# Summing the gathered v rows in four 32-token products per tile, two tiles at every second slot

### Which function is being tuned?

```python
def block(args):                      # tb: 128 tokens, ib: their 128 indices each, gb: their gates
    tb, ib, gb = args
    a = jax.nn.gelu(jnp.einsum('tkd,td->tk', jnp.take(u_tab, ib, axis=0), tb))
    return jnp.einsum('tk,tkd->td', gb * a, jnp.take(v_tab, ib, axis=0))
```

### What was edited?

The `v` rows of the sample tiles are gathered in another order. A gathered tile no longer holds one expert slot of 128 tokens but four expert slots of 32 tokens. Its indices and weights are therefore rearranged: TensorE multiplies the index parts (once per 32 slots) and the weights (once per head of 16) with columns of the identity, 16 tiny products each time, into the PSUM bank `swap`; VectorE takes the indices and ScalarE the weights from there. Instead of one 128x128 diagonal per slot, VectorE builds eight 128x32 matrices in one instruction. TensorE adds a `v` tile with four products of 32 output partitions and 256 columns each, each in another group of 32 output partitions, so that the sum of a tile lies rotated by column quarter; VectorE undoes that when it adds the output, in 14 instructions per tile in place of 8. TensorE takes two `v` tiles at every second slot instead of one at each, and there are 7 buffers for `v` rows instead of 6. Cut to its core:

```diff
-ROWS_V = 6
+ROWS_V = 7
+QUADS = 4
+TOKENS = P // QUADS
+YW = D // QUADS
+DIAGS = 24
+HALF_HEAD = TOPK // 2
...
+def index_slot(group):
+
+    return piece_slot(group, PARTS - 1) + (1 if group == 2 else 3)
+
+
+def weight_slot(head):
+
+    return TOPK * head + W_LAG
+
+
+INDEX_SLOTS = {index_slot(group): group for group in range(STILES * GROUPS)}
+WEIGHT_SLOTS = {weight_slot(head): head for head in range(STILES * PH)}
...
+        stacked = sb("stacked", [P, TOKENS])
+        w_v = sb("w_v", [P, 2, TOPK])
...
-        diag = view(E_AT + SCRATCH, TOPK, P)
-        y_tok = view(E_AT + SCRATCH + TOPK * P, D)
+        diag = view(E_AT + SCRATCH, DIAGS, TOKENS)
+        idx_v = view(E_AT + SCRATCH + DIAGS * TOKENS, 2, EXPERTS).bitcast(U32)
+        LAST_ROW = E_AT + SCRATCH + DIAGS * TOKENS + 2 * EXPERTS
+        y_tok = view(LAST_ROW + D, D)
...
+            def stack(values):
+
+                kinds, width = values.shape[1], values.shape[2] // QUADS
+                for g in range(QUADS):
+                    for n in range(QUADS):
+                        lo = n * TOKENS
+                        to = swap[lo:lo + TOKENS, g * kinds * width:(g + 1) * kinds * width]
+                        mm = pe.matmul(to.rearrange("p (k q) -> p k q", k=kinds), ident[:, g * TOKENS:(g + 1) * TOKENS],
+                                       values.rearrange("p k (q s) -> p k q s", s=QUADS)[:, :, :, n],
+                                       start=True, stop=True)
+                mm.then_inc(swap_full, 1)
+
+            def stack_indices(t, group):
+                swap_turn(t, ("idx", group))
+                pe.wait_ge(idx_ready, GROUPS * t + group + 1)
+                stack(scratch_of(t).best_i)
+
+            def stack_weights(l, t, h):
+                swap_turn(t, ("w", h))
+                pe.wait_ge(w_ready, (l * STILES + t % TILES - 1) * PH + h + 1)
+                stack(acts[:, None, h * TOPK:(h + 1) * TOPK])
...
+            def opens(e, part):
+
+                mine = (e + part) % QUADS, part // 2
+                return e < QUADS and all(((f + p) % QUADS, p // 2) != mine
+                                         for f in range(e + 1) for p in range(part if f == e else QUADS))
+
+            def add_rows(l, w):
+                j, e = w // EXPERTS, w % EXPERTS
+                t = tile_of(l, True, j)
+                s, came, _ = V_SLOT[t, e]
+                pe.wait_ge(diag_ready, (l * STILES * EXPERTS + w) // HALF_HEAD + 1)
+                pe.wait_ge(rows_v_in[s], 16 * came)
+                row = v_row_of(t, e)
+                for part in range(QUADS):
+                    to = (e + part) % QUADS * TOKENS
+                    cols = slice(part * YW, (part + 1) * YW)
+                    mm = pe.matmul(y_acc[to:to + TOKENS, cols], diag[:, w % DIAGS, :], row[:, cols],
+                                   start=opens(e, part), stop=e >= EXPERTS - QUADS, skip_group_check=True)
+                mm.then_inc(rows_v_free, 1)
...
+                    if n in INDEX_SLOTS:
+                        stack_indices(tile_of(l, True, INDEX_SLOTS[n] // GROUPS), INDEX_SLOTS[n] % GROUPS)
+                    if n - 2 in WEIGHT_SLOTS:
+                        head = WEIGHT_SLOTS[n - 2]
+                        stack_weights(l, tile_of(l, True, head // PH), head % PH)
                     at_n = n - M_LAG
-                    if at_n >= 0:
+                    if at_n >= 0 and at_n % 2:
                         j, e = at_n // EXPERTS, at_n % EXPERTS
-                        t = tile_of(l, True, j)
-                        s, came, _ = V_SLOT[t, e]
-                        pe.wait_ge(diag_ready, (first + j) * EXPERTS + e + 1)
-                        pe.wait_ge(rows_v_in[s], 16 * came)
-                        for half in range(2):
-                            cols = slice(half * 512, (half + 1) * 512)
-                            mm = pe.matmul(y_acc[:, cols], diag[:, e % TOPK, :], v_row_of(t, e)[:, cols],
-                                           start=e == 0, stop=e == EXPERTS - 1)
-                        mm.then_inc(rows_v_free, 1)
+                        for w in (at_n - 1, at_n):
+                            add_rows(l, w)
...
+                    if n - 3 in WEIGHT_SLOTS:
+                        head = WEIGHT_SLOTS[n - 3]
+                        take_weights(l, head, SWAP[tile_of(l, True, head // PH), ("w", head % PH)])
...
+            def take_weights(l, head, turn):
+
+                act.wait_ge(swap_full, turn + 1)
+                if l or head >= 2:
+                    act.wait_ge(diag_ready, 2 * (l * STILES * PH + head - 1))
+                act.copy(w_v[:, head % 2, :].rearrange("p (q g) -> p g q", g=QUADS),
+                         swap[:, 0:TOPK].rearrange("p (g q) -> p g q", g=QUADS)).then_inc(swap_taken, 1)
...
+                dve.tensor_reduce(stacked[:, :], ident.rearrange("p (s m) -> p m s", s=QUADS), AX.X, ALU.add)
...
+            def take_indices(t, group):
+
+                l, s = t // TILES, scratch_of(t)
+                dve.wait_ge(swap_full, SWAP[t, ("idx", group)] + 1)
+                to = s.best_f[:, 0, :].rearrange("p (q g) -> p g q", g=QUADS)
+                frm = swap[:, 0:2 * PER_GROUP].rearrange("p (g k q) -> p g k q", g=QUADS, k=2)
+                dve.tensor_scalar(to, frm[:, :, 0, :], float(NKEYS), table_base[:, l:l + 1], ALU.mult, ALU.add)
+                dve.drain()
+                dve.tensor_tensor(to, to, frm[:, :, 1, :], ALU.add).then_inc(swap_taken, 1)
+                dve.drain()
+                dve.tensor_copy(idx_v[:, t % 2, group * PER_GROUP:(group + 1) * PER_GROUP], s.best_f[:, 0, :])\
+                    .then_inc(idx_v_ready, 1)
...
+            def weigh(t, h):
+                hs = slice(h * TOPK, (h + 1) * TOPK)
+                head_weights(t, h)
+                dve.tensor_tensor(acts[:, hs], acts[:, hs], g_w[:, t % 2, hs], ALU.mult).then_inc(w_ready, 1)
+
+            def spread_weights(l, head, half):
+
+                t, w = tile_of(l, True, head // PH), TOPK * head + half * HALF_HEAD
+                if half == 0:
+                    dve.wait_ge(swap_taken, SWAP[t, ("w", head % PH)] + 1)
+                if l or w >= DIAGS:
+                    done = l * STILES * EXPERTS + max(w - DIAGS + HALF_HEAD, 0)
+                    dve.wait_ge(rows_v_free, v_done(done))
+                at_d = w % DIAGS
+                dve.tensor_tensor(diag[:, at_d:at_d + HALF_HEAD, :],
+                                  stacked[:, None, :].to_broadcast([P, HALF_HEAD, TOKENS]),
+                                  w_v[:, head % 2, half * HALF_HEAD:(half + 1) * HALF_HEAD, None]
+                                  .to_broadcast([P, HALF_HEAD, TOKENS]), ALU.mult).then_inc(diag_ready, 1)
...
-                    w = n - W_LAG
-                    if 0 <= w < STILES * EXPERTS:
-                        j, e = w // EXPERTS, w % EXPERTS
-                        t = tile_of(l, True, j)
-                        if e % TOPK == 0:
-                            head_weights(t, e // TOPK)
-                        row = first * EXPERTS + w
-                        if w >= TOPK:
-                            before = w - TOPK
-                            dve.wait_ge(rows_v_free, tile_of(l, True) * EXPERTS + before + 1)
-                        dve.tensor_scalar(diag[:, e % TOPK, :], ident, acts[:, e:e + 1], g_w[:, t % 2, e:e + 1],
-                                          ALU.mult, ALU.mult).then_inc(diag_ready, 1)
+                    if n - 2 in INDEX_SLOTS:
+                        group = INDEX_SLOTS[n - 2]
+                        take_indices(tile_of(l, True, group // GROUPS), group % GROUPS)
+                    if n in WEIGHT_SLOTS:
+                        weigh(tile_of(l, True, WEIGHT_SLOTS[n] // PH), WEIGHT_SLOTS[n] % PH)
+                    for half in range(2):
+                        if n - 5 - half * HALF_HEAD in WEIGHT_SLOTS:
+                            spread_weights(l, WEIGHT_SLOTS[n - 5 - half * HALF_HEAD], half)
...
-                add_output(tile_of(l, True, j), half, x_s[:, :, j * P:(j + 1) * P],
-                           [g2_s[:, k:k + 1] for k in range(KC)])
+
+                dve.wait_ge(swap_full, SWAP[tile_of(l, True, j), f"out{half}"] + 1)
+                for k in range(4 * half, 4 * half + 4):
+                    turned_by = k // 2 * TOKENS
+                    for lo, hi, frm in ((0, P - turned_by, turned_by), (P - turned_by, P, 0)):
+                        if lo < hi:
+                            to = x_s[:, k, j * P + lo:j * P + hi]
+                            at_k = k % 4 * P + frm
+                            ins = dve.scalar_tensor_tensor(to, swap[:, at_k:at_k + hi - lo], g2_s[:, k:k + 1], to,
+                                                           ALU.mult, ALU.add)
+                ins.then_inc(swap_taken, 1)
...
+                which = idx_v if t % TILES else idx
+                if t % TILES and e % PER_GROUP == 0:
```

(52 more changed lines are left out.)

### What does the profiler show before the change?

One profiled execution on the slowest core, in us unless ns is written; L12 is line 12 of the kernel. 1 busy time (PEld: TensorE's weight loads), 2 busy tenths in 40 slices (PEclk: granted clock), 3 DMA queues, 4 the chain that ended last, 5 costly groups with the idle time before them and its releaser, 6 DMA issues.

```text
span 4758.7 us, 39557 instructions
## 1 busy us (share of the span) xinstructions
PE 3966.9 (83%) x12079; PEld 2054.7 (43%) x12079; DVE 3162.5 (66%) x7479; ACT 670.5 (14%) x1355; POOL 2551.3 (54%) x2570
## 2 busy tenths in 40 slices
PE   8878887779988888888877898886998897777777
PEld 4544346546544433443433444663654443322223
DVE  0259886686666754665568787758765687776763
ACT  1231350110001000110010206211110101100000
POOL 0005565255656654565556654534655666676774
PEclk9888998889999999989899899998999999999999
DMA  9548789699999999999999886987999999999997
GB/s 286 183 164 322 254 276 366 231 355 398 396 362 366 379 391 382 367 367 387 372 368 369 317 311 214 325 289 269 399 396 364 361 386 359 399 408 386 402 409 294
DMA packets 591362, 1621.66 MB, mean 341 GB/s; under 512 B 52064, under 2 KB 218544, under 8 KB 589874
## 3 DMA queue, kind: packets, MB, share of 16 engines
q0 software_dynamic: 368640, 1342.34, 74.1%
q1 hardware_dynamic: 221938, 276.62, 17.0%
q10 hardware_dynamic: 576, 0.16, 0.0%
HBM read 1616.16 MB, written 2.79 MB: 340 GB/s over the span
## 4 chain that ended last, share of the span: by engine, by line
PE 33%; DMA 32%; DVE 17%; POOL 8%; issue 5%; ACT 2%; DVEq 2%; SPq 1%; PEldq 0%; PEld 0%; ACTq 0%
DMA rows<-in_peer_u_dram,idx 22%; PE ps L1517 10%; PE ps L1036 8%; POOL rows L2437 7%; DVE rows L2321 6%; PE ps L1043 4%; DMA ring<-in_w_in_dram 3%; DMA rows<-in_peer_v_dram,idx 3%; PE ps L1006 2%; DMA work<-in_peer_v_dram,idx 2%; DVE work L2365 2%; PE ps L1291 2%; PE ps L1146 1%; POOL work L2437 1%; SPq L862 1%
## 5 line engine op out<-in xcount | busy, mean ns | idle before, releaser
L2437 POOL DMA_INDIRECT rows<-in_peer_u_dram,idx x1280 | 1305.3, 1020 | 1436.3 <-DVE dots L2321 824.8
L2321 DVE CUSTOM_DVE_ANT_0 rows<-rows,ps 128x1024 f32<-128x1024 f32 x1024 | 1246.8, 1219 | 895.6 <-DMA rows<-in_peer_u_dram,idx 880.3
L1517 PE MATMUL ps<-rows,work 128*128 128x512 f32 x2736 | 1305.9, 614 | 261.6 <-DMA rows<-in_peer_v_dram,idx 208.0
L2437 POOL DMA_INDIRECT rows<-in_peer_v_dram,idx x940 | 924.8, 984 | 553.0 <-issue 232.8
L1517 PEld LDWEIGHTS ps<-rows,work 128*128 128x128 f32 x2736 | 506.1, 195 | 971.3 <-issue 805.0
L1517 PE MATMUL ps<-work 128*128 128x512 f32 x1360 | 647.7, 607 | 93.7 <-DMA work<-in_peer_v_dram,idx 91.1
L1036 PE MATMUL ps<-h_s,ring 128*128 128x256 f32 (+1 forms) x1792 | 477.0, 428 | 66.3 <-DMA ring<-in_w_in_dram 66.3
L1036 PEld LDWEIGHTS ps<-h_s,ring 128*128 128x128 f32 x1792 | 355.8, 200 | 193.0 <-issue 76.8
L1517 PEld LDWEIGHTS ps<-work 128*128 128x128 f32 x1360 | 247.4, 191 | 436.7 <-issue 369.1
L2437 POOL DMA_INDIRECT work<-in_peer_v_dram,idx x340 | 320.4, 942 | 189.0 <-PE ps L1517 108.4
L2404 DVE TENSOR_SCALAR work<-cst,acts,g_w 128x128 f32<-128x128 f32 x1024 | 368.6, 362 | 35.0 <-PE ps L1517 10.4
(11 more groups left out here) (283 smaller groups left out, 3346.1 us busy)
## 6 DMA issues: line engine op xcount, KB each, us to landing
ring<-in_w_in_dram SPq DMA_DIRECT2D x92, 1024.0 KB, 12.4
ring<-in_w_ada_dram SPq DMA_DIRECT2D x48, 1024.0 KB, 12.7
ring<-in_peer_wq_dram SPq DMA_DIRECT2D x48, 1024.0 KB, 11.4
ring<-in_w_out_dram SPq DMA_DIRECT2D x24, 1024.0 KB, 8.5
rows<-in_peer_u_dram,idx POOLq DMA_INDIRECT x1280, 7.9
rows<-in_peer_v_dram,idx POOLq DMA_INDIRECT x940, 7.7
ring<-in_tables_dram SPq DMA_DIRECT2D x10, 1024.0 KB, 7.9
ring<-in_w_branch_c_dram SPq DMA_DIRECT2D x16, 512.0 KB, 10.4
```

Source lines behind the costliest of these rows:

```text
L1517: mm = pe.matmul(y_acc[:, cols], diag[:, e % TOPK, :], v_row_of(t, e)[:, cols], start=e == 0, stop=e == EXPERTS - 1)
L2321: dve.tensor_tensor_reduce(rows[:, s, :], rows[:, s, :], tok, 1.0, 0.0, ALU.mult, ALU.add, dots[:, e:e + 1]).then_inc(rows_u_free, 1)
L2437: pool.indirect_dma_start(to, None, table, bass.IndirectOffsetOnAxis(ap=idx[:, t % 2, e:e + 1], axis=0)).then_inc(came, 16)
```

### How long did it take before?

| | before |
|---|---|
| time, median of 3 (lowest to highest) | 4756.86 us (4747.25 to 4757.12) |
| span of the profiled execution | 4758.7 us |
| busy: PE / DVE / ACT / POOL | 83% / 66% / 14% / 54% |
| indirect DMA queue | 1342.34 MB, 74.1% of 16 engines' span |
| weights' DMA queue | 276.62 MB, 17.0% |
| chain that ended last | PE 33%, DMA 32%, DVE 17%, POOL 8%, issue 5% |
| diagonals (L2404, DVE) | 1024 of 362 ns, 368.6 us |

### Did it help?

The kernel now needs 0.98% less time.

The kernel takes 4706.53 us at the median (4700.11 to 4713.3, four runs) beside 4753.93 us before (4747.25 to 4757.12): a ratio of 0.9902, 95% interval 0.9887 to 0.9918, 47 us faster. The profiled executions are 4758.7 and 4705.4 us long, 53.3 us apart.

What follows compares the result with a forecast made beforehand. Row gathers were taken to bound the two sample stages. Three stretches at 402 GB/s (114 us) plus perhaps 40 elsewhere gave a ceiling of some 155 us; about half, 80 us, was taken: 4,677 us, range 4,605 to 4,765.

Steps and rivals of the forecast that it cites:

- the forecast side: Whole kernel: faster by over 0.2%, given 0.70; within 0.2% had 0.10, slower 0.20.
- the gathers bound the sample stages: Two sample stages: DMA engines 93% to 102% busy; VectorE waits 401 us for u rows in 1,400 us of the first.
- the gap to the possible rate: Three long sample-stage stretches: gathers at 380, 353 and 381 GB/s, against 402 GB/s with little mixing woven in.
- The price of a v tile on TensorE: TensorE's sums before the change: two products per v tile, 2 x 618 ns = 1.24 us.
- The forecast of 0.5 us: TensorE's sums after the change: four narrow products overlap in large part, to perhaps 0.5 us per v tile.
- most of GpSimd's wait for TensorE would go: Gathers: most of GpSimd's 206 us wait for v buffers should go with narrow products and a seventh buffer.
- The seventh buffer: v row gathers: named beside the narrow products as removing most of GpSimd's wait for TensorE; no separate size.
- the cheaper diagonals are off the path: VectorE in the sample stages: diagonals become cheaper, but VectorE waits for rows; no gain sized.
- The ceiling of 155 us: Both sample stages at 402 GB/s: 27, 61 and 26 us from three stretches, 114 together, plus perhaps 40 elsewhere.
- The strongest way to the other side: Sample stages: serial narrow products and exchanges that hold up gathers give 4,843 us; slower had chance 0.20.
- the narrow products run one after another: TensorE's sums, in the slower case: four halves of 618 ns, or 1.24 us per tile as before.
- each of the 96 exchanges of indices and weights holds the gathers up by 0.9 us: Exchanges through one PSUM bank, in the slower case: each a chain over three engines, 86 us in all.

### Why was the prediction right or wrong?

The prediction was 4,677 us and the measurement 4706.5, inside the range and on the forecast side, but 47 us of gain in place of 80. The main cause of the outcome: in the sample stages GpSimd's gathers stop when no buffer is free; the seventh v buffer shortens these stops, the narrow products with the cheaper diagonals that belong to them bring a gain of their own, and taking two v tiles at every second slot, which holds a buffer longer, gives part of both back. The numbers that show it: a seventh buffer alone in the kernel before brings 37 us (4717.0), and GpSimd's wait for TensorE from 3,300 to 4,600 us falls from 87.3 to 52.9 us with it; narrow products and their diagonals with 6 buffers and one tile a slot bring 26 us (4727.8); both together 75 us (4679.3); and pairing the tiles takes 27 of these back (4706.5). With the pairs but without the seventh buffer the kernel is slower than before, 4802.6 us.

What makes the 26 us is shown only in part. About 11 of them lie at the end of the run, where TensorE's cheaper tile counts by itself (below). For the rest the sums, 0.79 in place of 1.91 us a tile on TensorE, and the diagonals, 368.6 us before and about 54 us after on VectorE, are both possible: with 6 buffers and one tile a slot GpSimd's wait for TensorE did not fall on the whole (203.2 and 198.5 us from 1,300 to 2,600 us, 87.3 and 114.1 us from 3,300 to 4,600), and its wait for VectorE's dot products did (205.5 to 185.6 and 145.3 to 112.0 us). No kernel with one tile a slot had one without the other.

Point by point:

- That the gathers bound the sample stages and the same bytes are moved, so that only the gap to the possible rate can be closed, held: 52.3 of the 53.3 us between the two profiles lie in the three later sample tiles of the two stages, and from the last tile sum of layer 1 to the first of layer 2 it is 1,062.7 and 1,062.8 us.
- The step that failed: the pairing of tiles was not priced. It has a cost of 27 us at 7 buffers and 75 us at 6, because the first tile's buffer is released one slot of woven work later: with one tile a slot, GpSimd's wait for TensorE from 3,300 to 4,600 us was 53.6 in place of 78.4 us at 7 buffers and 114.1 in place of 164.1 us at 6. With that single part undone the kernel took 4679.3 us, 2 us from the forecast. That agreement is partly luck, as the next points show.
- The price of a v tile on TensorE was read wrongly. It was taken as two products of 618 ns, 1.24 us. The same row counts 1,107 products and the next group 552 for some 408 tiles, so each product stands in the trace as two records, four per tile, and the cost was 1.91 us. The forecast of 0.5 us after the change was 0.79. The ratio, 2.5 expected and 2.4 measured, was near, by luck: both of its terms were too low.
- That most of GpSimd's wait for TensorE would go failed: it fell from 206 to 146.5 us between 1,300 and 2,700 us, and only from 87.3 to 78.4 us between 3,300 and 4,600 us. That TensorE's cost can act through this wait was right for tiles taken in pairs: with each product of the changed kernel made four times, which brings TensorE's time in the sums from 810.6 back to 1972.2 us, GpSimd's wait between 3,300 and 4,600 us doubled from 78.4 to 160.0 us, and the time rose to 4802.9.
- The seventh buffer was named in half a sentence, without a time of its own. Alone in the kernel before it brings 37 us, four fifths of the net gain.
- That the cheaper diagonals are off the path because VectorE waits for u rows was wrong. With about the removed time put back on VectorE the kernel took 4730.4 us, 24 us more, although VectorE still waited for rows. An engine with four buffers can wait on the whole and yet cost time: where rows had already landed, its dot products followed each other at 1.64 in place of 1.15 us, and each later release delays the next gather.
- The ceiling of 155 us, for all stretches at the 402 GB/s of the best one, counted 61 us for the stretch from 2,300 to 2,800 us, of which the change lifted nothing (353 and 351 GB/s; the last sample tile of the layer, most of which lies in it, takes 387.5 and 387.2 us). What follows 2,650 us there belongs to the next layer's prompt stage, as the prediction said, and should have been left out. And 402 GB/s is no limit: from 4,100 to 4,300 us the changed kernel moves 409.
- The strongest way to the other side, 4,843 us, had two legs. One was that the narrow products run one after another; they do not, at 0.79 us a tile beside 1.91. The other was that each of the 96 exchanges of indices and weights holds the gathers up by 0.9 us, a figure that no row gave. It was not seen as such: moving the exchanges later gave 4698.4 us, not parted from the change, but TensorE's wait only moved to the diagonals, so their cost is open.

The part of the gain that is TensorE's alone is plain at the end of the run, where only v tiles are left. GpSimd's gathers there, first before the change, then after (start in us, length; in brackets the wait and what ended it):

```profile
4710.23 0.94 POOL L2437 DMA_INDIRECT rows<-in_peer_v_dram,idx  x1 [0.78 <-PE ps L1517]
4711.94 0.94 POOL L2437 DMA_INDIRECT rows<-in_peer_v_dram,idx  x1 [0.78 <-PE ps L1517]
4713.66 0.94 POOL L2437 DMA_INDIRECT work<-in_peer_v_dram,idx  x1 [0.78 <-PE ps L1517]
```

```profile
4658.01 0.94 POOL L2566 DMA_INDIRECT rows<-in_peer_v_dram,work  x1 [0.34 <-PE ps L1571]
4659.28 0.94 POOL L2566 DMA_INDIRECT rows<-in_peer_v_dram,work  x1 [0.34 <-PE ps L1571]
4660.56 0.94 POOL L2566 DMA_INDIRECT rows<-in_peer_v_dram,work  x1 [0.34 <-PE ps L1571]
```

Before, a tile took 1.72 us there and every gather waited for TensorE; after, it takes 1.28 us. From the end of the last dot product to the last tile sum it was 43.4 us and is 31.8, 11.6 of the 53.3 us between the two profiles. With the seventh buffer alone in the kernel before it stayed at 43.4 us, and with narrow products, 6 buffers and one tile a slot it was 32.8 us.

### What carries over to other kernels?

When an in-order queue feeds several consumers, price a change by how long each consumer keeps its buffer, in slots of the program, and not by the consumer's busy time alone: here a deferral of one slot cost 75 us with six buffers and 27 with seven. Try the extra buffer on the old kernel first; here it alone brought 37 us where the whole change brought 47. And check the count of a row against the work that it stands for before using its mean as the price of one piece.

### What did the runs show of the hardware?

Four products into four groups of 32 output partitions overlap fully when TensorE is kept at it. With each made four times, the run's clock was 0.919 and 4,096 sets of four took 1972.2 us, 0.48 us a set, beside 1.91 us for the wide products of the kernel before at about the same clock (0.936): 4.0 times. The Trainium skill's page "TensorEngine Tiling (Array Packing)", under "Theoretical Speedup", states up to 4 times for a small dimension of 32 or less; the trace agrees.

The changed kernel gets only 2.4 times of it: where little else is woven in, its tiles come one by one, each as its rows land, and the granted clock is lower, 0.97 before and 0.68 after on the mean from 3,300 to 4,600 us. TensorE's sums in the changed kernel around 4,000 us:

```profile
4001.38 0.64 PE L1571 MATMUL ps<-work 128*32 128x256 f32 x8 [2.54 <-DMA work<-in_peer_v_dram,work]
4004.34 1.08 PE L1571 MATMUL ps<-work 128*32 128x256 f32 x8 [2.31 <-DMA work<-in_peer_v_dram,work]
4006.94 1.08 PE L1571 MATMUL ps<-rows,work 128*32 128x256 f32 x8 [1.52 <-DMA rows<-in_peer_v_dram,work]
```

Each line is one tile, after a wait of 1.5 to 2.5 us for its rows. The first took 0.64 us at a granted clock of 1.00, the level of 2.4 GHz, and the other two 1.08 us each at 0.50, the level of 1.2 GHz. The Trainium skill's page "TensorE: Matmul & The Clock Gate", under "What's actually happening", names these two clock states and has the lower one follow on idleness; the rows agree, with 0.97 at 1,081 us of TensorE's work in 1,300 and 0.68 at 665. Whether the lower clock cost any of the 47 us was not isolated.
